# A deep retrieval kernel: the third unit's query for one chunk alone behind the attention, and five groups of dots and products in and behind it

**Profiler page.** How to read it: one execution, slowest core, us unless ns; L and a number is a source line. 1 busy time by engine, 2 the same in 40 slices (tenths; PEclk the granted TensorE clock), 3 DMA queues, 4 the chain that set the end, 5 groups by cost and what they waited for, 6 DMA issues and landing times.

```text
span 2339.8 us, 27431 instructions
## 1 busy us (share of the span) xinstructions
PE 1639.4 (70%) x9193; PEld 716.9 (31%) x9193; DVE 1551.2 (66%) x3640; ACT 875.4 (37%) x2596; POOL 944.3 (40%) x840
## 2 busy tenths in 40 slices
PE   7998987777876666766555766678787765555556
PEld 3655543323333222323211212225453311111111
DVE  1227767887767677777767676653868877766654
ACT  2223443445443233443333444442523333332323
POOL 1213244545453444444444454430343545444441
PEclk8999998889898878888777987888998877766788
DMA  9999899999999999999999999994699999999996
GB/s 398 384 370 354 343 390 420 421 420 416 420 413 420 420 419 414 415 414 417 413 417 411 421 420 419 417 388 162 266 386 418 419 422 421 421 421 421 422 421 290
DMA packets 140490, 927.92 MB, mean 397 GB/s; under 512 B 17063, under 2 KB 24007, under 8 KB 33342
## 3 DMA queue, kind: packets, MB, share of 16 engines
q0 software_dynamic: 112816, 807.16, 83.8%
q1 hardware_dynamic: 27390, 119.01, 12.8%
q10 hardware_dynamic: 144, 0.01, 0.0%
HBM read 924.97 MB, written 1.15 MB: 396 GB/s over the span
## 4 chain that ended last, share of the span: by engine, by line
DMA 45%; PE 27%; DVE 16%; issue 5%; ACT 5%; POOL 2%; SPq 0%; POOLq 0%; DVEq 0%; ACTq 0%
DMA arena<-in_uv,small 43%; PE bank L1465 13%; DVE arena L2412 8%; PE bank L797 3%; POOL arena L736 2%; PE bank L762 2%; ACT aux L1728 2%; DMA arena<-in_ada 1%; PE bank L153 1%; PE bank L783 1%; DVE aux L2334 1%; PE bank L944 1%; ACT small L1721 1%; PE bank L1278 1%; PE bank L774 1%
## 5 line engine op out<-in xcount | busy, mean ns | idle before, releaser
L736 POOL DMA_INDIRECT arena<-in_uv,small x765 | 898.9, 1175 | 1173.1 <-PE bank L1465 887.5
L1465 PE MATMUL bank<-arena,aux 64*64 64x512 f32 x5896 | 917.8, 768 | 620.7 <-ACT aux L1728 583.6
L2412 DVE CUSTOM_DVE_ANT_0 arena<-arena,h 128x1024 f32<-128x1024 f32 x765 | 922.8, 1228 | 460.5 <-DMA arena<-in_uv,small 454.2
L1465 PEld LDWEIGHTS bank<-arena,aux 64*64 64x64 f32 x5896 | 259.3, 171 | 1214.2 <-ACT aux L1728 695.7
L1721 ACT ACTIVATE small<-small 128x4 f32<-128x4 f32 (+3 forms) x212 | 43.4, 205 | 1097.0 <-DVE small L2412 1096.9
L1728 ACT ACTIVATE aux<-aux,small 128x64 f32<-128x64 f32 x768 | 206.4, 337 | 7.0 <-ACT small L1721 0.2
L1703 ACT ACTIVATE aux<-small 128x64 f32<-128x64 f32 x768 | 204.4, 336 | 11.6 <-DVEq L2403 2.6
L797 PE MATMUL bank<-hT,aux 128*128 128x256 f32 (+1 forms) x752 | 159.6, 367 | 4.7 <-ACT hT L1534 2.5
L797 PEld LDWEIGHTS bank<-hT,aux 128*128 128x128 f32 x752 | 130.2, 190 | 47.8 <-issue 27.0
L1675 ACT ACT_TABLE_LOAD x73 | 93.7, 1283 | 1.3
L2412 DVE DVE_READ_ACCUMULATOR2_ANT small<- 128x1 f32 x768 | 62.9, 82 | 0.0
(11 more groups left out here) (318 smaller groups left out, 1647.1 us busy)
## 6 DMA issues: line engine op xcount, KB each, us to landing
arena<-in_ada SPq DMA_DIRECT2D x36, 1024.0 KB, 10.3
aux<-in_w_query SPq DMA_DIRECT2D x43, 512.0 KB, 8.2
arena<-in_uv,small POOLq DMA_INDIRECT x765, 15.0
arena<-in_w_head SPq DMA_DIRECT2D x16, 512.0 KB, 10.1
hT<-in_ada SPq DMA_DIRECT2D x7, 1024.0 KB, 8.5
arena<-in_w_qkv SPq DMA_DIRECT2D x3, 2048.0 KB, 14.9
h<-in_ada SPq DMA_DIRECT2D x5, 1024.0 KB, 12.6
arena<-in_w_o SPq DMA_DIRECT2D x4, 1024.0 KB, 10.0
```

What stands on the lines that cost most here:

```text
L736: nc.gpsimd.indirect_dma_start(out=slot_at(pos), out_offset=None, in_=d["uv"][unit // FIRST], in_offset=bass.IndirectOffsetOnAxis(ap=self. ...
L1465: last = nc.tensor.matmul(bank[2 * r + m][out:out + 64, :], self.dg[rr, (s + o) % 8, :], slot_at(at)[rr, cols], start=first, stop=False)
L2412: last = nc.vector.tensor_tensor_reduce(out=slot_at(at)[:, 0:D], in0=slot_at(at)[:, 0:D], in1=h[:, c * D:(c + 1) * D], scale=1.0, scalar=0 ...
```

**Old kernel.**

- time, median of 3 runs: 2344.12 us (2343.33 to 2344.27)
- time of the profiled execution: 2341.56 us, its span 2339.8 us
- TensorE matmul, busy share: 70%
- VectorE, busy share: 66%
- ScalarE, busy share: 37%
- GpSimd, busy share: 40%
- DMA, mean rate over the span: 397 GB/s
- chain that ended last: DMA 45%, TensorE 27%, VectorE 16%
- costliest step of that chain: the gathers into the arena, 43%

**Reference program.**

```python
def peer_ffn(h, w_query, sub_k1, sub_k2, u_tab, v_tab):
    q = (t @ w_query).reshape(nt, PEER_HEADS, 2, PEER_HALF_DIM)
    s1 = jnp.einsum('thd,hkd->thk', q[:, :, 0], sub_k1)
    s2 = jnp.einsum('thd,hkd->thk', q[:, :, 1], sub_k2)
    v1, i1 = lax.top_k(s1, PEER_TOPK)
    v2, i2 = lax.top_k(s2, PEER_TOPK)
    cand = (v1[..., :, None] + v2[..., None, :]).reshape(nt, PEER_HEADS, PEER_TOPK * PEER_TOPK)
    top_s, top_pos = lax.top_k(cand, PEER_TOPK)
    expert_idx = jnp.take_along_axis(cand_idx, top_pos, axis=-1)
    gates = jax.nn.softmax(top_s, axis=-1)
...
    a = jax.nn.gelu(jnp.einsum('td,thkd->thk', tc, u_tab[ec]), approximate=False)
    return jnp.einsum('thk,thkd->td', gc * a, v_tab[ec])
```

**Modification.**

- The third unit's query (head 2) is split: `third_query` makes it for the first latent chunk (the third chunk of all) into bank 6 behind the attention, ScalarE copies it (`third_query_copy`), `third_score` scores it, and VectorE finds its tops and chooses unit 34 ahead of the last residual addition, instead of inside unit 33. `third_job` makes the query of the other chunk alone.
- In the second chunk's attention VectorE takes the dots of group 0 one head earlier, those of group 1 at once in head 4, those of group 2 in head 6; group 3 stands behind the attention. The tops of unit 33 move from head 2 to head 3, the first stage of its choice from head 4 to 5.
- ScalarE and TensorE follow: the products of groups 0, 1 and 2 stand in the attention (2 was behind it), 3 before the last part of the output projection (3 was behind it), and group 0 of unit 33 behind the projection (it was in the loop over units).
- The places of unit 33's second four gathers become 10, 11, 7 and 8, which wait for products of group 3; 2 to 5, 12, 13 and 14 take the gathers behind them.

```diff
@@ -247,7 +247,7 @@
     def ring_places(self):
 
         self.place, self.freed_by, self.turn, holder = [], [], [], {}
-        start = (9, 6, 0, 1, 10, 11, 7, 8) * 2 + (9, 6, 0, 1, 2, 3, 4, 5, 12, 13, 14)
+        start = (9, 6, 0, 1, 10, 11, 7, 8) * 3 + (2, 3, 4, 5, 12, 13, 14)
         first = (6, 0, 1, 2, 3, 5, 4, 6, 0, 1, 2, 11)
         for n in range(SLOTS):
             if n < len(first):
@@ -359,8 +359,8 @@
             sem(n) for n in ("slots_free", "dots_done", "gelu_done", "gate_ready", "gid_done", "diag_ready", "acc_free"))
         chain, warmed, part_used, acc_copied, closed, half_summed, half_added, rows_turned = (
             sem(n) for n in ("chain", "warmed", "part_used", "acc_copied", "closed", "half_summed", "half_added", "rows_turned"))
-        kv_loaded, gqa_loaded, rows1_loaded = (
-            sem(n) for n in ("kv_loaded", "gqa_loaded", "rows1_loaded"))
+        kv_loaded, gqa_loaded, rows1_loaded, third_stage = (
+            sem(n) for n in ("kv_loaded", "gqa_loaded", "rows1_loaded", "third_stage"))
         w_q_loaded, w_o1_loaded = [sem(f"w_q_loaded{i}") for i in range(2)], [sem(f"w_o1_loaded{i}") for i in range(2)]
         m1_copied, line_landed, rows_spread = sem("m1_copied"), sem("line_landed"), sem("rows_spread")
         zsq_done, zmean_done, zsqrt_done, zrstd_done, z_ready, zt_done, zt_copied = (
@@ -400,6 +400,9 @@
 
         def start_of(n):
             return n % FIRST == 0
+
+        def ahead(n, g):
+            return n == 0 and g < 2 or (n, g) == (FIRST + 1, 0)
 
         def idx_count(unit, half=1):
 
@@ -791,10 +794,10 @@
                         last = nc.tensor.matmul(b[:, 0:width], wk_head[:, k, :], cT[:, KQ + k, 0:width], start=(k == 0), stop=(k == KKV - 1))
                     last.then_inc(kp_done, 1)
 
-                def queries(weights, side, lo, width, at):
+                def queries(weights, side, lo, width, at, b=Q_BANK):
 
                     for k in range(KD):
-                        last = nc.tensor.matmul(Q_BANK[:, side * 256 + at:side * 256 + at + width], weights[:, k, :], hT_at(k, lo, width),
+                        last = nc.tensor.matmul(b[:, side * 256 + at:side * 256 + at + width], weights[:, k, :], hT_at(k, lo, width),
                                                 start=(k == 0), stop=(k == KD - 1))
                     return last
 
@@ -822,18 +825,30 @@
                         pe.wait_ge(q_copied, j + 2 + 2 * layer_of(j))
                     queries(self.wq[:, side], side, 0 if j < H else CTX, 256, 0).then_inc(q_done, 1)
 
+                def third_query():
+
+                    for side in range(2):
+                        pe.wait_ge(w_q_loaded[side], 32 + 48 * side)
+                        last = queries(self.wq_third[side], side, CTX, P, 0, bank[6])
+                    last.then_inc(q_done, 1)
+
+                def third_score():
+
+                    pe.wait_ge(o_copied, last_count(2 * H, 2 * H - 1))
+                    pe.wait_ge(third_stage, 1)
+                    score(0, self.keys_third).then_inc(third_stage, 1)
+
                 def third_job():
 
                     pe.wait_ge(q_copied, 20)
                     for side in range(2):
-                        pe.wait_ge(w_q_loaded[side], 32 + 48 * side)
-                        queries(self.wq_third[side], side, CTX, 256, 0).then_inc(q_done, 1)
+                        last = queries(self.wq_third[side], side, CTX + P, P, P)
+                    last.then_inc(q_done, 1)
 
                 def third_scores():
 
                     pe.wait_ge(q_copied, 21)
-                    pe.wait_ge(tops_done, 18)
-                    score(0, self.keys_third)
+                    pe.wait_ge(tops_done, 19)
                     score(1, self.keys_third).then_inc(sc_done, 1)
 
                 def late_scores():
@@ -1318,7 +1333,7 @@
                             between[u]()
                         if 1 <= u <= H:
                             g_transposes(first + u - 1)
-                        if 2 <= u < H + 2:
+                        if 2 <= u < H + 2 and u != 3:
                             g_values(first + u - 2)
 
                 def late_out(n, lo=0, hi=H):
@@ -1373,17 +1388,17 @@
                     def first_group():
                         pe.wait_ge(o_copied, last_count(2 * H, H + 1))
                         combine(FIRST, 0)
-
-                    def second_group():
-                        late_out(0, 0, 3)
-                        combine(FIRST, 1)
-
-                    g_attention(H, {0: next_score, 2: lambda: turned_transposes(7), 4: first_group, 5: tops_taken, 7: second_group})
+                        tops_taken()
+
+                    g_attention(H, {0: next_score, 2: lambda: turned_transposes(7), 3: lambda: g_values(H + 1), 4: first_group,
+                                    5: lambda: combine(FIRST, 1), 7: lambda: combine(FIRST, 2), 8: lambda: late_out(0, 0, 3)})
+                    third_query()
                     late_out(0, 3, 5)
-                    combine(FIRST, 2)
+                    combine(FIRST, 3)
+                    third_score()
                     late_out(0, 5, H)
                     late_out(1)
-                    combine(FIRST, 3)
+                    combine(FIRST + 1, 0)
                     pe.wait_ge(hf_ready, NC + 2)
                     transposes(3, h, (bank[6], bank[7]), ft_done)
                     pe.wait_ge(ft_copied, 12)
@@ -1480,7 +1495,7 @@
                         second_layer()
                         continue
                     for g in range(NG):
-                        if n or g > 1:
+                        if not ahead(n, g):
                             combine(n, g)
                         if start_of(n):
                             if g == 0:
@@ -1647,11 +1662,17 @@
 
                 scored = S_BANK[:].rearrange("p (s c n) -> p s c n", s=2, c=2)
 
+                def third_query_copy():
+
+                    act.wait_ge(q_done, 35)
+                    act.wait_ge(sc_done, 18)
+                    nc.scalar.copy(self.qT[:, :, 0:P], bank[6][:].rearrange("p (s n) -> p s n", s=2)[:, :, 0:P]).then_inc(third_stage, 1)
+
                 def third_queries():
 
                     act.wait_ge(q_done, 36)
                     act.wait_ge(sc_done, 19)
-                    nc.scalar.copy(self.qT, Q_BANK[:].rearrange("p (s n) -> p s n", s=2)).then_inc(q_copied, 1)
+                    nc.scalar.copy(self.qT[:, :, P:2 * P], Q_BANK[:].rearrange("p (s n) -> p s n", s=2)[:, :, P:2 * P]).then_inc(q_copied, 1)
 
                 def copy_later(layer):
 
@@ -2047,7 +2068,7 @@
                             g_exps(first + u)
                         if 1 <= u <= H:
                             g_copies(first + u - 1)
-                        if u >= 2:
+                        if u >= 2 and u != 3:
                             g_out_copies(first + u - 2)
                         if u in between:
                             between[u]()
@@ -2100,17 +2121,24 @@
                     raw_sqrt(7)
                     gates(FIRST, False)
                     def first_group():
+                        turned_copies(7)
+                        g_out_copies(H + 1)
                         gated_identities(FIRST, 0)
                         group(FIRST, 0)
 
-                    g_attention(H, {2: lambda: turned_copies(7), 3: first_group, 5: lambda: gates(FIRST + 1, False), 6: lambda: group(FIRST, 1)})
-                    group(FIRST, 2)
+                    def third_group():
+                        gates(FIRST + 1, False)
+                        group(FIRST, 2)
+
+                    g_attention(H, {2: first_group, 4: lambda: group(FIRST, 1), 6: third_group})
                     group(FIRST, 3)
+                    third_query_copy()
+                    gated_identities(FIRST + 1, 0)
+                    group(FIRST + 1, 0)
                     warm_sqrt()
                     ffn_norm(3, NC + 1)
                     row_copies(3, (bank[6], bank[7]), ft_done, ft_copied, 10)
                     warm_gelu()
-                    gated_identities(FIRST + 1, 0)
 
                 def copy_accumulators(c):
 
@@ -2633,12 +2661,19 @@
                         choose(FIRST + 1, 2)
                         choose(FIRST + 1, 3)
 
-                    g_attention(H, {0: lambda: raw_scale(7), 1: half_turned, 2: next_tops, 3: lambda: dots(FIRST, 0, range(GRP)),
-                                    4: lambda: choose(FIRST + 1, 1), 5: lambda: dots(FIRST, 1, (0, 1)), 6: lambda: dots(FIRST, 1, (2, 3))},
-                                {4: rest_chosen})
-                    dots(FIRST, 2, range(GRP))
+                    g_attention(H, {0: lambda: raw_scale(7), 1: half_turned, 2: lambda: dots(FIRST, 0, range(GRP)), 3: next_tops,
+                                    4: lambda: dots(FIRST, 1, range(GRP)), 5: lambda: choose(FIRST + 1, 1),
+                                    6: lambda: dots(FIRST, 2, range(GRP))},
```

(15 more changed lines are left out.)

**Outcome.** The edit hardly moved the run time (+0.29%).

| | before | changed |
|---|---|---|
| median | 2343.53 us | 2348.99 us |
| range | 2340.28 to 2345.09 | 2346.38 to 2353.03 |
| ratio, 95% interval | | 1.0029 [1.0022, 1.0036] |
| profiled execution, its span | 2341.56, 2339.8 us | 2351.46, 2349.7 us |

The change makes the kernel slower, by 0.29% (5.5 us by the medians). The profiled executions differ by more, 9.9 us, since that of before lies 2 us under its median and that of the change 2.5 us above; what follows accounts for these two executions. From the page of the changed kernel, its span and the 40 rates: where two slices were very low before, four in a row are now under 380 GB/s.

What follows compares the result with a forecast made beforehand. The prediction took the DMA queues as the bound from 1740 us on, at 418 GB/s, with slack from 1665 to 1690. It counted 9 us won and 4 lost, 5 net: 2339.0 us, range 2330 to 2347.

Steps and rivals of the forecast that it cites:

- The front: From 1665 to 1690 us, at 268 GB/s: earlier dots free places sooner and win most of 9.0 us.
- What was given back: Behind the attention: third query and work before the addition bring rows about 10 us later, half covered; 4 us lost.
- Unit 33's second batch no longer needs the projection: Gathers that waited for places 2 to 5: together with unit 34's earlier indices, this covers about half the delay.
- Unit 34's indices come earlier: Gathers of unit 34: together with unit 33's second batch freed from the projection, this covers about half the delay.
- The strongest case against the forecast: At places 12 to 14: late score holds the addition 15 us or more, queues run dry, 2349 us; slower 0.16.

Runs made afterwards that it cites:

- the old places: The changed kernel with unit 33's second four gathers put back to places 2, 3, 4 and 5; 2360.50 us, ratio to before 1.0079.
- the dots first: The changed kernel with the dots of unit 33's first group moved in front of the third unit's search on VectorE; 2347.65 us, ratio to before 1.0038.

**Why the prediction was wrong.**

The prediction was 2339.0 us, 5 us faster: 9 us won in front of the second chunk's rows, 4 us given back. The kernel became 0.29% slower (5.5 us by the medians, 9.9 us between the two profiled executions, from which the figures here come).

**The front was right.** The prediction said that dots in the attention would come 5.2 and 8 to 9 us earlier and the second and third batches of gathers 5 and 9 us sooner. They came 4.4 and 7.2, 4.9 and 8.6 us earlier, and the rate of the queue between 1665 and 1690 us rose from 268 to 395 GB/s, worth 7.6 us.

**What was given back was mis-sized: 4 us foreseen, 17 us in the profile.** This is the step that failed. The prediction let the second chunk's rows come about 10 us late; they came 19.5 us late (1735.3 instead of 1715.8; 18.6 counted from the first gather of the layer). The parts, from the two traces:

- 11.8 us because the projection ends later (1721.60 instead of 1709.84). Some 5.1 of it is the attention's end (its last normalisation at 1693.95 instead of 1688.85, with twelve dots instead of eight inside it, four of them 4.9 us); 3.6 is the third query and 0.5 its score; 2.7 is the first piece of the projection, which now stands behind the last heads. The prediction priced the query alone, at 3; it set the attention's later end and the moved piece, 7.8 us together, at nothing and gave no reason. With the third query put back as it was, and nothing else, rows were still 7.7 us late.
- 5.4 us because the addition waits for VectorE when the projection is done (1727.05 against 1721.60). The search needs the early score, the score stands behind the products of the fourth group, and VectorE idles 12.6 us for it; then search, choice and four dots take 14.9 us. The prediction had these durations (about 4, 7 and 4.9 us). With the 3 us of the query that is 18.9 us of work for a delay of about 10, so it took some 9 us as hidden without saying behind what, and the wait for the score stood in no term of its sum.
- 2.4 us because both halves of the addition now follow each other, and because ScalarE reaches the squares later.

**"Unit 33's second batch no longer needs the projection" gained nothing.** In the changed kernel it waited for the products of the fourth group, behind the third query, and was issued at 1710.64 us; before, when it waited for the projection, it was issued at 1710.65.

**"Unit 34's indices come earlier" was to cover half of the delay, and did not.** With early indices the gathers ran on until all places were full, at 1754, and the next was issued at 1772.15. What freed places was the chain behind the rows: late queries, weights, unit 35's score (1768.00 instead of 1754.59), whose search stands in VectorE's order in front of unit 34's dots.

**The main cause, shown alone.** The change delays the second chunk's rows, and all that follows them, by more than it wins in front. With nothing changed but 16 us of idle work in front of the last residual addition of the kernel before, rows came 12.0 us late and the time rose by 0.42% (interval 0.25 to 0.59%); the end of the profile moved by 10.9 us, with the gather into place 12 waiting 12.4 us for the rows. So a delay at this point cost nearly its own length. The change delays the rows by 18.6 us on the same count, its 7.6 us in front pay for a part, and its profile ends 9.0 us later. The changed kernel without its third query, with rows 7.7 us late, is 0.12% slower than before (0.03 to 0.22%) where the whole change is 0.29% slower.

These runs do not separate the places that the rows free from the late queries behind the rows. The profiles point to the end of that chain: the end came 3.0 us late where unit 34's first dot came 3.7 us late, and 5.6 to 12.2 us late where that dot came 10.6 to 13.5 us late, while the rows were anything from 6.3 to 19.2 us late.

**The rival that stands beside it.** The third query alone, on the kernel before, already costs 0.31%, with rows only 6.3 us late. In its profile some 8 of the 12.5 us by which unit 34 was late were one product of TensorE that released ScalarE late, for a cause that is not in the trace. Such a late release is in all five profiles with the early third query (8.4, 2.5, 1.5, 0.8 and 0.8 us) and in none of the three without it, so it may come with the split of the query. How much of that 0.31% it makes in other executions stays open; in the change itself it is 1.5 to 2.5 us of the 12.6 by which unit 34 is late.

The list of places as the cause is out: with the old list the changed kernel gets slower still (0.79% above before). In its profile the queue idles 11 us more by 1740 us and gets part of it back, for an end 3.2 us later than the change's; why its other executions took some 7 us longer still is open.

The strongest case against the forecast was named: 2349 us if the late score held the addition by 15 us or more, with a chance of 0.16 for a slower kernel. The last half of the addition did begin 18.5 us later (1728.50 instead of 1709.96), held by the projection, the score, the search and the dots together and not by the score alone. That the median came out at 2348.99 us is luck, since no sum stands behind the 2349.

**What to carry to other kernels.**

When a change wins time in front of a stage, list every instruction that it puts between there and the next release, on each engine in its own order, and add them to that release: the gain counts once, the delay counts until the queue is full again. Work moved into an idle stretch is free only if its input is there when the stretch begins; here it idled 12.6 us for a score and then ran on the path. If a transfer queue is the bound, compare kernels by the time that the queue stood idle, stretch by stretch: here that sum came within 0.5 us of the difference of the spans.

**What was not expected of the hardware.**

- In all five profiles with the early third query a product of TensorE whose matmuls had all started released ScalarE late: by 8.4 us with the third query alone, by 2.5 and 1.5 us in the two profiles of the change, by 0.8 us with the old places and with the dots first. In the longest, gathers ran at 422 to 430 GB/s meanwhile. TensorE shows no work from 1743.26 us to 1752.15; its granted clock fell from full speed to 0.50 at about 1747 us, and the next query took 6.26 us instead of 3.84.
- Work that came earlier did not always end earlier by as much, for the granted clock was lower there: with the dots first the rows came 4.5 us sooner, and TensorE's first work on them took 5.94 us at a granted clock of 0.53 where the change took 3.71 us at 1.00.
- A load of 512 KB of query weights takes a median of 7.8 us to landing over the changed run. TensorE waited for it in front of unit 35's query by 2.19 us before and 2.38 us with the dots first, but only 0.36 us in the change, where the loads were issued from 1749.7 us on and the query started at 1758.4.
